# Table transfers merged, weights scaled in place of context rows, and two orders changed in a two-layer decoder kernel

### What is the reference?

```python
# layer 0: a = rms(h); (hc, gc, gb, cq, ckv, kpe) = split(a @ w_in_ab)
#   conv branch: y_conv = gb * conv3(gc * hc)
#   latent attention: ckv = rms(ckv); kpe = rope(kpe); q = (rms(cq) @ w_uq); attend over ckv, kpe
#   (prompt: causal over 512 positions; sample: 2048 cached positions in pages, and the new ones)
#   h += concat(y_conv, y_att) @ w_out_ab
# layer 1: z = gelu(rms(h) @ w_in_c); v = rms(z[1024:]); h += (u * (tril(w_s) v + b_s)) @ w_out_c
# after each layer:
h = h + _sqrelu_mlp(_rms(h, norm_ffn[i]), w_ff1[i], w_ff2[i])
h = h + sigmoid(_rms(h, norm_ple[i]) @ w_ple_gate[i]) * (p[i] @ w_ple[i])
# at the end y = _rms(h, norm_f), with _rms(x, g) = x * rsqrt(mean(x*x) + 1e-6) * g
```

### Which lines change?

- Small tables: `gains` travels with the first part of `x`; `ident`, `select`, `flags`, `state` and `bias` are one transfer (`fixed`), the rope tables, `kv_gain`, `turn_sum` and `new_mask` another (`tables`), `mask` stays by itself. Gathers of the first sample's rows wait for `tables`, no longer for eight transfers. One convolution unit is issued ahead of `wuk`, `wuv` and `wukT`.
- The gain of the first norm is multiplied into a copy of `wkv` on VectorE instead of into each of three blocks of context rows.
- 22 matmuls of ones and one small activation are put at the very start.
- The splitting of units 1 to 8 is placed otherwise on ScalarE and VectorE; unit 4's high part goes to buffer 0. ScalarE's third high part waits for the store of `kv` alone, not for that of `tails` as well.
- Last norm: the squares are taken with a scale, so that GpSimd has two operations instead of four behind the last sum. The left half of `y` is stored by ScalarE's queue, the right by SyncE's.

```diff
--- before.py
+++ after.py
...
+WARM = 22
...
+        wkv_scaled = rows3(hid_room[:, 4 * 4 * KV:4 * 4 * KV + KD * KV], KD)
...
-        high_of = lambda i: highs[split_of[i] % HIGHS]
+
+        high_of = lambda i: highs[split_of[i] if split_of[i] < 4 else (0, 4, 1, 2, 3)[(split_of[i] - 4) % HIGHS]]
...
-            x, w = rows3(a["x"], KD), rows3(a["wkv"], KD)
+            w = rows3(a["wkv"], KD)
             contexts = a["xc"].rearrange("p (b k t) -> p b k t", b=NCTX, k=KD)
-            sp.dma_start(gains[:], a["gains"]).then_inc(gains_loaded, 16)
             for i in range(4):
-                two = slice(2 * i, 2 * i + 2)
-                sp.dma_start(x0[:, two, :], x[:, two, :]).then_inc(x_part_loaded[i], 16)
+                first, last = N_GAINS * (i > 0) + 2 * NT * i, N_GAINS + 2 * NT * (i + 1)
+                if i == 0:
+                    sp.dma_start(input_room[:, 0:last], a["x"][:, 0:last]).then_inc(x_part_loaded[0], 16)
+                else:
+                    sp.dma_start(input_room[:, first:last], a["x"][:, first:last]).then_inc(x_part_loaded[i], 16)
                 if i % 2 == 0:
                     sp.dma_start(wkv[:, 2 * i:2 * i + 4, :], w[:, 2 * i:2 * i + 4, :]).then_inc(wkv_loaded[i // 2], 16)
             for b in range(2):
                 sp.dma_start(xc[:, b], contexts[:, b]).then_inc(xc_loaded[b], 16)
             sp.dma_start(wq, rows3(a["wq"], KD)).then_inc(wq_loaded, 16)
             sp.dma_start(xc[:, 2], contexts[:, 2]).then_inc(xc_loaded[2], 16)
+            sp.dma_start(fixed[:], a["fixed"]).then_inc(fixed_loaded, 16)
             conv_unit(0)
             conv_unit(1)
+            sp.dma_start(scratch[:, 0:N_TABLES], a["tables"]).then_inc(tables_loaded, 16)
             sp.dma_start(wuq, rows3(a["wuq"], 3)).then_inc(wuq_loaded, 16)
-            sp.dma_start(ident[:], a["ident"]).then_inc(ident_loaded, 16)
-            sp.dma_start(state, rows3(a["state"], NCH)).then_inc(state_loaded, 16)
-            sp.dma_start(rope, a["rope"].rearrange("p (b s c) -> p b s c", b=4, s=2)).then_inc(att_loaded, 16)
-            sp.dma_start(q_rope, a["q_rope"]).then_inc(att_loaded, 16)
-            sp.dma_start(kv_gain, a["kv_gain"].to_broadcast([P, R])).then_inc(att_loaded, 16)
-            sp.dma_start(mask, a["mask"]).then_inc(att_loaded, 16)
-            sp.dma_start(new_mask, rows3(a["new_mask"], NS)).then_inc(att_loaded, 16)
-            sp.dma_start(flags[:], a["flags"]).then_inc(att_loaded, 16)
-            sp.dma_start(select[:], a["select"]).then_inc(att_loaded, 16)
-            sp.dma_start(turn_sum, a["turn_sum"]).then_inc(att_loaded, 16)
-            for u in (2, 3):
+            sp.dma_start(mask, a["mask"]).then_inc(mask_loaded, 16)
+            for u in (2, 3, 4):
                 conv_unit(u)
             sp.dma_start(wuk.rearrange("p k m -> p (k m)"), a["wuk"]).then_inc(attw_loaded, 16)
             sp.dma_start(wuv.rearrange("p k m -> p (k m)"), a["wuv"]).then_inc(attw_loaded, 16)
             sp.dma_start(wukT.rearrange("p i r -> p (i r)"), a["wukT"]).then_inc(attw_loaded, 16)
-            for u in (4, 5):
-                conv_unit(u)
+            conv_unit(5)
             sp.dma_start(h[:], a["xt"]).then_inc(h_loaded, 16)
             for l in range(2):
                 sp.dma_start(pemb[l][:].rearrange("p k t -> p (k t)"), a[f"pemb{l}"]).then_inc(pemb_loaded, 16)
@@ -470,7 +476,6 @@
                 unit(i)
 
             sp.dma_start(tri[:], a["tri"]).then_inc(gmlp_loaded, 16)
-            sp.dma_start(bias[:], a["bias"]).then_inc(gmlp_loaded, 16)
             for i in range(SLOTS, len(JOBS)):
...
-            sp.wait_ge(left_out_ready, 1)
-            sp.dma_start(a["y"][:, 0:WIDE], h[:, 0:WIDE]).then_inc(y_stored, 16)
             sp.wait_ge(right_out_ready, 1)
             sp.dma_start(a["y"][:, WIDE:], h[:, WIDE:]).then_inc(y_stored, 16)
             sp.wait_ge(y_stored, 16 * 2)
-            sp.wait_ge(stored, 16 * 2)
+            sp.wait_ge(kv_stored, 16)
+            sp.wait_ge(tails_stored, 16)
...
         def _(pool):
             step, _ = stepper(pool, pool_step)
-            pool.memset(ones[:], 1.0).then_inc(consts_set, 1)
+            pool.memset(ones[:], 1.0).then_inc(ones_set, 1)
+            pool.memset(spare, 1.0).then_inc(spare_set, 1)
...
-            pool.wait_ge(att_loaded, 16 * 8)
+            pool.wait_ge(tables_loaded, 16)
             gather_rows(0)
+
+            pool.wait_ge(tile_full, T["kv3"] + 1)
             pool.wait_ge(attw_loaded, 48)
...
-            pool.dma_start(a["kv"], kvt[:, 0, 0:KV]).then_inc(stored, 16)
+            pool.dma_start(a["kv"], kvt[:, 0, 0:KV]).then_inc(kv_stored, 16)
...
-            pool.dma_start(a["tails"], tails.rearrange("p c i t -> p (c i t)")).then_inc(stored, 16)
-            pool.wait_ge(gmlp_loaded, 48)
+            pool.dma_start(a["tails"], tails.rearrange("p c i t -> p (c i t)")).then_inc(tails_stored, 16)
+            pool.wait_ge(gmlp_loaded, 32)
...
+            pool.wait_ge(ss_ready, 8)
+            step(pool.tensor_tensor(n_ss(6), n_ss(6), n_ss(8), ALU.add))
+            step(pool.tensor_scalar(n_ss(6), n_ss(6), EPS, None, ALU.add))
             pool.wait_ge(ss_ready, 9)
-            step(pool.tensor_tensor(n_ss(6), n_ss(6), n_ss(8), ALU.add))
             step(pool.tensor_tensor(n_ss(6), n_ss(6), n_ss(9), ALU.add))
-            token_scale(6, 9)
+            step(pool.tensor_tensor(t_rstd(6), n_ss(6), exponent[:], ALU.pow), t_rstd_ready)
 
...
-            pe.wait_ge(consts_set, 5)
+
+            pe.wait_ge(ones_set, 1)
+            for i in range(WARM):
+                pe.matmul(bank("ct")[:, 0:P], ones[:], ones[:], start=True, stop=True)
+            pe.wait_ge(consts_set, 4)
...
-                pe.wait_ge(xc_ready, b + 1)
+                pe.wait_ge(xc_loaded[b], 16)
                 for k in range(KD):
-                    ins = mm(bank(t)[:, 0:KV], xc[:, b, k, :], wkv[:, k, :], k, KD)
+                    if b == 0 and k % 4 == 0:
+                        pe.wait_ge(wkv_ready, k // 4 + 1)
+                    ins = mm(bank(t)[:, 0:KV], xc[:, b, k, :], wkv_scaled[:, k, :], k, KD)
...
+            act.wait_ge(spare_set, 1)
+            step(act.activation(spare[:, 0:1], spare[:, 1:2], ACT.Square))
...
-                    if n >= HIGHS:
-                        wait_released(act, released_by(SPLITS[n - HIGHS]))
+                    if n > HIGHS or n == 4:
+                        wait_released(act, released_by(SPLITS[n - HIGHS if n > 4 else 0]))
...
-                        act.wait_ge(stored, 32)
+                        act.wait_ge(kv_stored, 16)
                     elif n == 3:
                         full("y3")
-                    elif n == 4:
+                    elif n == 5:
 
                         act.wait_ge(x_ready, 4)
...
-            split_highs(3)
+            split_highs(4)
...
-            boundary(1, 7, 8)
+
+            act.wait_ge(tails_stored, 16)
+            boundary(1, 5, 7)
...
-                mark(act.activation(last_squares[:, some], h[:, some], ACT.Square, accum_out=n_ss(8 + i)), ss_ready)
+                mark(act.activation(last_squares[:, some], h[:, some], ACT.Square, scale=D ** -0.5, accum_out=n_ss(8 + i)), ss_ready)
             act.wait_ge(h_gained, 1)
             act.wait_ge(t_rstd_ready, 5)
             act.activation(h[:, 0:WIDE], by_token[0], ACT.Copy, scale=t_rstd(6)).then_inc(left_out_ready, 1)
+            act.wait_ge(left_out_ready, 1)
+            act.dma_start(a["y"][:, 0:WIDE], h[:, 0:WIDE]).then_inc(y_stored, 16)
...
+            def scale_weights(i):
+                some = slice(4 * i, 4 * i + 4)
+                dve.wait_ge(wkv_loaded[i], 16)
+                dve.tensor_tensor(wkv_scaled[:, some, :], wkv[:, some, :], across(gains_of(0)[:, some], KV), ALU.mult).then_inc(wkv_ready, 1)
+
             for i in range(4):
                 two = slice(2 * i, 2 * i + 2)
                 dve.wait_ge(x_part_loaded[i], 16)
                 dve.tensor_tensor(xg[:, two, :], x0[:, two, :], across(gains_of(0)[:, two], NT), ALU.mult).then_inc(xg_ready, 1)
+                if i % 2:
+                    scale_weights(i // 2)
             dve.wait_ge(sq0_ready, 1)
             step(dve.tensor_reduce(ssum[:], rows3(sq, KD).rearrange("p k t -> p t k"), AX, ALU.add), x_sum_ready)
 
             def context(b):
                 dve.wait_ge(sqc_ready, b + 1)
-                dve.tensor_tensor(xc[:, b], xc[:, b], across(gains_of(0), P), ALU.mult).then_inc(xc_ready, 1)
                 dve.tensor_reduce(xc_sum[:, b, :], rows3(sqc[b], KD).rearrange("p k t -> p t k"), AX, ALU.add).then_inc(xc_sum_ready, 1)
 
             context(0)
             context(1)
...
-            split_lows(1)
-            x_split_low(0, 0, 4, Y[:, 0:4, :], 2)
             full("cc")
             step(dve.tensor_copy(n_scale, bank("cc")[:, 0:4]), free("cc"))
             for s in range(NS):
```

(66 more changed lines are left out.)

58 lines of the change are left out of this document (22 added, 36 removed).

### Where does the old version spend its time?

One profiled execution on the slowest core, in us unless ns is written; L12 is line 12 of the kernel. 1 busy time (PEld: TensorE's weight loads), 2 busy tenths in 40 slices (PEclk: granted clock), 3 DMA queues, 4 the chain that ended last, 5 costly groups with the idle time before them and its releaser, 6 DMA issues.

```text
span 417.3 us, 5369 instructions; the slowest of 8 cores (410.7 to 417.3 us)
## 1 busy us (share of the span) xinstructions
PE 381.5 (91%) x2013; PEld 299.3 (72%) x2013; DVE 318.8 (76%) x368; ACT 258.9 (62%) x285; POOL 24.5 (6%) x39
## 2 busy tenths in 40 slices
PE   2699999999978899999999989999899999998991
PEld 1378995565757688888888867777678888886761
DVE  1555556467894999999988778879999999777752
ACT  0433013356524968988767587997788887666632
POOL 1002140000010003000000020200000000000011
PEclk9999999999996989999999999999999999999897
DMA  7999989044976899999999999999999999999101
GB/s 196 334 328 292 341 282 313 22 133 171 279 219 210 269 342 313 345 348 339 346 341 340 333 339 338 335 341 349 319 344 340 347 335 338 342 347 331 60 0 50
DMA packets 20169, 117.81 MB, mean 282 GB/s; under 512 B 2920, under 2 KB 4616, under 8 KB 7600
## 3 DMA queue, kind: packets, MB, share of 16 engines
q1 hardware_dynamic: 18880, 112.59, 80.9%
q0 software_dynamic: 1264, 4.89, 3.5%
HBM read 116.75 MB, written 0.72 MB: 281 GB/s over the span
## 4 chain that ended last, share of the span: by engine, by line
PE 60%; DVE 15%; DMA 13%; ACT 6%; issue 4%; SPq 1%; POOL 0%; DVEq 0%; ACTq 0%; POOLq 0%
PE psum L559 18%; PE psum L881 13%; PE psum L883 13%; PE psum L882 13%; DMA slot_room<-in_weights 10%; DVE low L1414 6%; ACT high L1083 4%; DMA full_room<-in_x 2%; PE psum L830 2%; DVE slot_room L1388 1%; DVE x_low L1511 1%; DVE high_room L1364 1%; DVE high_room L1370 1%; DVE hid_room L1604 1%; DVE ssum L1276 0%
## 5 line engine op out<-in xcount | busy, mean ns | idle before, releaser
L1414 DVE TENSOR_TENSOR low<-slot_room,high 128x2048 fp32r<-128x2048 f32 x88 | 200.6, 2300 | 17.7 <-ACT high L1083 13.6
L1083 ACT ACTIVATE high<-slot_room 128x2048 fp32r<-128x2048 f32 x88 | 167.6, 1915 | 43.9 <-DMA slot_room<-in_weights 21.6
L881 PE MATMUL psum<-high,x_high 128*128 128x512 f32 x224 | 93.4, 417 | 6.5 <-DVE x_low L1511 5.4
L883 PE MATMUL psum<-high,x_low 128*128 128x512 f32 x224 | 88.8, 396 | 0.0
L882 PE MATMUL psum<-low,x_high 128*128 128x512 f32 x224 | 88.5, 395 | 0.0
L881 PEld LDWEIGHTS psum<-high,x_high 128*128 128x128 f32 x224 | 42.8, 191 | 17.9 <-issue 9.1
L881 PE MATMUL psum<-high,hid_high 128*128 128x512 f32 x128 | 51.2, 400 | 0.0
L882 PE MATMUL psum<-low,hid_high 128*128 128x512 f32 x128 | 50.5, 395 | 0.0
L883 PE MATMUL psum<-high,hid_low 128*128 128x512 f32 x128 | 50.4, 393 | 0.0
L883 PEld LDWEIGHTS psum<-high,x_low 128*128 128x128 f32 x224 | 42.8, 191 | 9.6
L882 PEld LDWEIGHTS psum<-low,x_high 128*128 128x128 f32 x224 | 42.9, 192 | 8.0 <-issue 0.5
(11 more groups left out here) (226 smaller groups left out, 369.1 us busy)
## 6 DMA issues: line engine op xcount, KB each, us to landing
slot_room<-in_weights SPq DMA_DIRECT2D x96, 1024.0 KB, 20.4
slot_room<-in_xc SPq DMA_DIRECT2D x3, 512.0 KB, 9.7
slot_room<-in_wq SPq DMA_DIRECT2D x1, 1536.0 KB, 13.5
slot_room<-in_wuq SPq DMA_DIRECT2D x1, 1536.0 KB, 22.3
slot_room<-in_wkv SPq DMA_DIRECT2D x2, 576.0 KB, 7.6
full_room<-in_x SPq DMA_DIRECT2D x4, 132.0 KB, 6.9
slot_room<-in_wuk SPq DMA_DIRECT2D x1, 512.0 KB
slot_room<-in_wuv SPq DMA_DIRECT2D x1, 512.0 KB
```

The lines of the kernel that those rows point to most:

```text
L881: pe.matmul(out, high[:, row, :], w_high[:, k, :], start=row == 0, stop=False)
L883: ins = pe.matmul(out, low[:, row, :], w_high[:, k, :], start=False, stop=last and k == 3)
L1083: act.activation(high_of(i)[:], unit_of(i), ACT.Copy).then_inc(high_ready, 1)
L1414: dve.tensor_tensor(low_of(i)[:], unit_of(i), high_of(i)[:].bitcast(F), ALU.subtract).then_inc(low_ready, 1)
```

### What were the times without the change?

| | before |
|---|---|
| time, median of 3 runs | 417.8 us (417.5 to 417.92) |
| profiled execution: its own time / span of its slowest core | 419.49 us / 417.3 us |
| spans of the cores | 410.7 to 417.3 us, core 3 the longest |
| mean granted clock of TensorE, core 3 / the others | 0.972 / 0.979 to 0.983 |
| busy, core 3: PE, DVE, ACT | 381.5, 318.8, 258.9 us |
| DMA | 117.81 MB, 282 GB/s over the span |

### What happened to the run time?

Change in run time: -2.4%.

| | before | changed |
|---|---|---|
| time, median | 417.86 us (417.5 to 418.44) | 408.3 us |
| ratio to before | 1 | 0.9761, 95% interval 0.9727 to 0.9794 |
| profiled execution: its own time / span of its slowest core | 419.49 / 417.3 us | 407.53 / 405.7 us |
| spans of the cores | 410.7 to 417.3 us | 401.5 to 405.7 us |

The undisturbed executions of the changed kernel took 407.15, 407.53 and 409.08 us; a fourth, in which one die was disturbed, lies in the median and not in the ratio.

The account below looks back on a forecast made before the run. The prediction took the DMA engines to bound the kernel from about 140 us on. Its terms, 3.4 + 3 + 0.8 + 0.6 = 7.8 us off 417.8, gave 410.0 us, range 406 to 413.5 us.

Parts of the forecast that it names:

- its two terms: At the start of the kernel: 3.4 us from scaled weights, 0.6 us from warming matmuls against lowered clock.
- The start, 3.4 us and 0.6 us for the clock: Start: TensorE waits for rows and two VectorE products, done by about 15 us, 3.4 us off; warming matmuls 0.6 us.
- The merged tables only save issue time ..., zero.: Transfers of small tables: merging saves only issue time on a queue full of bytes anyway, counted as zero.
- case against: Weight stream not brought forward as projections wait for bytes, clock falls again in attention: about 420 us; slower had chance 0.04.
- The warming matmuls: First 30 us: they may save up to 1 us of lowered clock, counted as 0.6 us.
- The order at the end of the attention, 3 us: End of attention: TensorE's first unit should come 2 to 4 us earlier, counted as 3 us.
- Both waits go: End of attention: TensorE's 3.52 us wait for small products and ScalarE's 4.91 us wait for the tails' store vanish.
- DMA engines bound the kernel; what changes inside the stream counts for nothing.: From about 140 us on: DMA share 1.00, 3.1 us per 1 MB unit, TensorE a little less; changes inside gain nothing.
- whatever comes earlier moves the end by as much: Weight stream: letting the first units be used earlier brings the whole stream and the end forward by the same amount.
- The last steps, 0.8 us: Very end: two small GpSimd steps, 0.27 us apart each, and a queued store issue go, 0.8 us.

### Why was the prediction right, and where its steps missed?

It forecast 410.0 us, 406 to 413.5, and the kernel took 408.3: a gain of 9.6 us by the medians (10.0 by the ratio) where 7.8 were forecast. Time, direction and range hold; several steps don't, and that the sum came so near is in part luck: the start brought 3.0 us more than its two terms, the order and the last steps 1.2 us less than theirs, and 1.5 us that stood in no term were lost later. The numbers are medians of the eight cores in the profiled executions unless a core is named; "the first split" is VectorE's first low part, and a kernel with something put back is the changed one otherwise.

**Main cause.** The start. TensorE's first product of context rows began at 13.0 us instead of 18.1, and from there to the first split it ran without a wait over 0.4 us or a lowered clock, so that the splitting of the large weights began at 107.9 us instead of 114.9: 7.0 us of a typical core's gain of about 8. The 1.9 us beyond the 5.1 of the product are waits for a unit (0.9 to 2.4 us on three cores) and stretches of lower clock (on four cores) that the kernel before had: from the product to the first split it took 96.7 us, but 95.0 on core 7, which had neither, and the changed kernel takes 94.9. With the gain of the norm multiplied into the context rows again, the product began at 16.0 us, the splitting at 112.4 us, and the ratio to the kernel before rose from 0.9761 to 0.9898, or by 1.4%. The order at the end of the attention brought 2.2 us. By the time alone the two parts can't be ranked, as with either put back the ratio was about the same (0.9875 with both edits of the start undone, 0.9876 with the old order); the stages of the traces rank them.

**The start, 3.4 us and 0.6 us for the clock.** Right mechanism, too small. The prediction had TensorE start at about 15 us, when VectorE has scaled the weights. It starts at 13.0. With the scaling put back on the rows the product still began 2.1 us earlier than before, and that step wasn't seen at all: the last part of `x` is there 1.1 us earlier (11.3 and 12.3 us), and ScalarE's load of a table (1.28 us, at 12.62 us and ahead of the squares before) is drawn to the very start by one dummy activation. How the 2.1 us split between the two is read from the timelines, no run took them apart. The other 3.0 us are the scaled weights. The 3.95 us of idle time that the term was taken from are those of the slowest core; on the others it was 1.4 to 3.3 us.

**"The merged tables only save issue time ..., zero."** This is the step that failed outright, as it took all of the transfers for one. Among them a 1 MB convolution unit is moved ahead of three attention weights. With that alone undone TensorE waited 3.4 to 5.3 us for it on all eight cores, then ran at the lower clock, the splitting began at 114.0 us, and the ratio was 0.9896. In the kernel before, where TensorE came later, it had waited 0.9 to 2.4 us for it on three cores. Undone together with the scaling it cost no more than either (0.9875). So it isn't a gain of its own beside the first, but what lets the first through. The prediction had the reordered weights only in its case against, and with the opposite sign (they "make the projections wait for bytes"). The merging as such wasn't measured by itself.

**The warming matmuls.** The loss by the clock was rightly seen in the rows (one core's context product took 5.84 us, now 4.15 on another) and given the wrong cure. Without the 22 matmuls no core had a lowered granted clock before 116 us; with them, but with the wait of 2.8 us between two groups of products back, five of eight had it, and three of eight in a second kernel with the same wait. What keeps the clock up at the start is that TensorE has no wait there. What the matmuls do is speed up the very first products: the first eight took 2.12 us on one core with them and 3.57 us without. The Trainium skill, "TensorE: Matmul & The Clock Gate", section "What's actually happening", says that "the default state is throttled, and activity releases the throttle". These two times agree with it, while the granted clock of the traces reads 1.00 over both and so doesn't show that state. The advice of the section "Why this matters for your kernels", for whoever wants to time matmuls, is to warm up first; here that bought 0.7 us on the first context product, and nothing behind it that is clear of noise.

**The order at the end of the attention, 3 us.** Counted from the first split, TensorE's first unit came 3.1 us earlier (9.5 us behind it, not 12.6), as forecast, but only 2.2 us were left at the 9th split; with the old order back the stretch was 36.5 us, not 34.2, and the ratio 0.9876. "Both waits go" was half right: TensorE's wait for VectorE went from 3.5 to 1.2 us on all eight cores, but ScalarE's wait of 4.91 us for a store had not been a cost. Before, TensorE waited for VectorE through the first half of it and had units to work on through the rest. In the new order the same wait, put back alone, cost 4.2 us in this stretch, and made it longer than the old order had it. The store is of 12 KB; the Trainium skill, "DMA: Bandwidth & Descriptors", section "Anatomy of one DMA", says that the semaphore can't fire until the last byte is confirmed in memory and fits 2.0 us plus the bytes. Here, with 1 MB transfers in flight, it took 7.0 us from issue to landing, and 6.1 to 7.6 us over the cores of four of the kernels.

**"DMA engines bound the kernel; what changes inside the stream counts for nothing."** Wrong in both halves. The row that has the DMA share at 1.00 from 160 to 200 us also has TensorE busy 40.00 of 40 us, so it can't tell which of the two binds. The last unit landed at 379.4 us where it had landed at 388.1, and on the slowest core 8 us ahead of its low part, yet the time from the 9th to the 73rd split did not get shorter: 196.0 us before, 197.5 after. In this stretch of the changed kernel ScalarE waited for a unit to land on three of the eight cores only, 1.5 to 2.6 us in all, and two of these took no longer than the cores without such a wait. In four of the six kernels with something put back the median was 197.5 us as well, wherever the transfers stood. TensorE and the splitting set that pace, 2.9 us a unit where no boundary between layers comes in (43.8 us for the last 15) and 3.1 us with the boundaries, and the transfers, at 3.1 us a unit, happen to be as slow. Where they do bind is the last 15 units, on some cores: 48.1 us instead of 43.8 on core 3 of the kernel before, which made it the slowest of the profiled execution by 4 us; at most 45.5 us after. And what changes inside the stream does count, as the next paragraph shows. The rule "whatever comes earlier moves the end by as much" held all the same, because the chain through TensorE is as rigid.

**What was given back.** Inside the stream the change also moved a split at one boundary between layers (that of the gMLP's output projection), which the list of changes doesn't name, and the 16 splits around it took 49.6 us on every core, and 48.5 before. That is the larger part of the 1.5 us lost. VectorE on core 5, before and then after:

```profile
290.63 2.29 DVE L1414 TENSOR_TENSOR low<-slot_room,high 128x2048 fp32r<-128x2048 f32 x1
...
300.72 4.49 DVE L1414 TENSOR_TENSOR low<-slot_room,high 128x2048 fp32r<-128x2048 f32 x2
```

```profile
282.94 0.61 DVE L1541 SCALAR_TENSOR_TENSOR x_low<-psum,input_room,x_high 128x128 fp32r<-128x128 f32 x2 [0.31 <-ACT x_high L1155]
...
290.30 6.69 DVE L1442 TENSOR_TENSOR low<-slot_room,high 128x2048 fp32r<-128x2048 f32 x3
```

The split that stood at 290.63 between two groups of pieces is now the third in a row behind them. TensorE's waits in the stretch add up to 4.2 us on core 5 and to 3.3 before, the longest being 2.1 and 1.4 us. On the two slowest cores of the changed kernel a stretch at the lower clock begins behind it, at 300 us, and the eight splits from the 57th take 23.4 us there, not the 21.8 of the other six; no core had that in the kernel before. Undoing this alone wasn't tried, so its cause is argued, not shown.

**The last steps, 0.8 us.** From the last low part to the end it is 20.2 us instead of 20.6. GpSimd, core 4: two operations now stand behind the last sum, one of them short.

```profile
400.74 0.19 POOL L552 TENSOR_TENSOR small<-small 128x1 f32<-128x1 f32 x1 [0.30 <-ACT hid_room L1279]
401.00 0.56 POOL L553 TENSOR_TENSOR small<-small,exponent 128x1 f32<-128x1 f32 x1
```

The two steps of 0.27 us are gone. The second store issue brought nothing that shows: on core 4 it is 4.0 us from the last scaling of `h` to the end in both kernels. So 0.8 was 0.4.

### What carries over to other kernels?

When a change makes an engine reach a point earlier, look through everything that it needs behind that point, in the order of the queue: here one line of transfer order decided over 6 of 7 us. Compare the stages on all cores rather than the slowest core with the slowest, and look for what made that one slow. A wait that is covered in the old order of an engine's program can be the costliest one in the new.

### What did the runs show of the hardware?

A lowered clock followed much shorter waits than I had expected: in the changed kernel five of eight cores went to 1.2 GHz at 117 to 119 us, behind a wait of 1.2 us and small products, and the other three did not, with the same program and the same wait; they followed at 146 to 147 us, behind a wait of 2.1 us. With a wait of 2.8 us at 13 us it was five of eight, and three of eight in a second kernel with the same wait; with 3.5 us at 120 to 128 us in the kernel before, and with 3.4 to 5.3 us at 52 us, it was all eight. So a short wait of TensorE can have a second price, which some cores pay and others don't, and the measured time is that of the slowest: a context product 3.0 us later, with a wait of 2.8 us ahead of it, became 4.5 us at the start of the splitting.
